# Moving the prompt pooling sums to GpSimd and the layer norm sums into the value projection

## What was changed

The prompt part of the pooling sums goes from VectorE to GpSimd, behind the four copies that GpSimd makes of the tails. There it is 22 instructions in one chain, each waiting for the one before: 10 shifted additions, 4 scalings, 4 short products for the first 16 tokens and 4 subtractions. The sample part stays on VectorE. On TensorE the key projection comes directly behind the input projection, then the transposes of the tails; the pooling matmuls come behind two parts of the value projection, the sums for the mean behind five parts, the sums for the variance behind six. ScalarE's copies take the same order, and parts 6 and 7 of the values are copied behind the square root.

```diff
--- before.py
+++ after.py
@@ -231,8 +231,9 @@
     g += memory_rows(1)
     g += [("ost", j) for j in range(3)]
     g += lin_x("f2", ODD_NORM)
-    g += lin_ss("win1", 12, ODD_NORM) + [("tail1",), ("tail2",)]
-    g += mem_k(1) + [("pw", i) for i in range(4)] + mem_v(1) + [("mu",), ("var",)]
+    v1 = mem_v(1)
+    g += lin_ss("win1", 12, ODD_NORM) + mem_k(1) + [("tail1",), ("tail2",)]
+    g += v1[:2] + [("pw", i) for i in range(4)] + v1[2:5] + [("mu",)] + v1[5:6] + [("var",)] + v1[6:]
     g += lin_x("wout1", CROSS_NORM[1])
     g += cross(1)
     g += [("logit",)] + [("htok", c, j) for c in range(3) for j in range(2)] + [("rank",)]
@@ -760,6 +761,33 @@
             nc.gpsimd.tensor_copy(tl1[:, :, 15:23], us[:, :, :, PST])
             nc.gpsimd.tensor_copy(tl2[:, :, 0:30], gp[:, :, NP:NP + 30])
             nc.gpsimd.tensor_copy(tl2[:, :, 30:38], gs[:, :, :, CK - 1]).then_inc(sem("tail1_ready"), 1)
+            made = [0]
+
+            def pstep(ins):
+
+                made[0] += 1
+                ins.then_inc(sem("pool_chain"), 1)
+                pool.wait_ge(sem("pool_chain"), made[0])
+
+            pool.wait_ge(sem("rows_cleared"), 32)
+            n_up = PST + NP
+            pv = nc.gpsimd
+            for g, win in enumerate(WINDOWS):
+                src, width, lo = up[:, g, :], 1, 0
+                bufs = [w2t, w4t]
+                while width < win:
+                    dst = bufs[0]
+                    pstep(pv.tensor_tensor(dst[:, lo + width:n_up], src[:, lo + width:n_up], src[:, lo:n_up - width], ALU.add))
+                    src, lo, width = dst, lo + width, 2 * width
+                    bufs = bufs[::-1]
+                u_, other = up[:, g, PST:], bufs[0]
+                pstep(pv.tensor_scalar(other[:, PST:], src[:, PST:], 1.0 / win, None, ALU.mult))
+                at = g * (PST + 1)
+                pstep(pv.tensor_tensor(other[:, PST:2 * PST + 1], src[:, PST:2 * PST + 1], const("invcnt")[:, at:at + PST + 1], ALU.mult))
+                pv.tensor_tensor(pooled[:, g, 0:NP], other[:, PST:], u_, ALU.subtract).then_inc(sem("pool_chain"), 1)
+                made[0] += 1
+                pool.wait_ge(sem("pool_chain"), made[0])
+                pool.sem_inc(sem("pooled_p"), 1)
             taken(pool, ("tail2",))
             for dst, src in ((pool_p[0, 0], tok1[0:15, :]), (pool_s[0, :, PST - 1, :], tok1[15:23, :]),
                              (conv_p[0, 0], tok2[0:30, :]), (conv_s[0, :, CK - 2, :], tok2[30:38, :])):
@@ -1268,23 +1296,27 @@
 
 
             linear("win1", 6, [8], h_in, ready=ODD_NORM)
+            memory_k(1)
             pe.wait_ge(sem("tail1_ready"), 1)
             for key, src, n in ((("tail1",), tl1, 23), (("tail2",), tl2, 38)):
                 o = begin(key)
                 for t in range(4):
                     ins = tr(o[0:n, t * P:(t + 1) * P], src[:, t, :], ident)
                 end(key, ins)
-            memory_k(1)
+            tokmajor("xv1", range(2))
             pe.wait_ge(sem("pw_in"), 16)
             pe.wait_ge(sem("pooled"), 4)
+            pe.wait_ge(sem("pooled_p"), 4)
             for g in range(OT):
                 o = begin(("pw", g))
                 end(("pw", g), mm(o[:, 0:T], pw[:, g, :], pooled[:, g, :], start=True, stop=True))
-            tokmajor("xv1")
+            tokmajor("xv1", range(2, 5))
             pe.wait_ge(sem("conv_taps"), OT * (CK - 1))
             sumsq(("mu",), lambda k: mixo[:, OT + k, :], OT, T)
+            tokmajor("xv1", range(5, 6))
             pe.wait_ge(sem("csq_ready"), 1)
             sumsq(("var",), lambda k: csq[:, k, :], OT, T)
+            tokmajor("xv1", range(6, 8))
             pe.wait_ge(sem("conv_act"), 4)
             for g in range(OT):
                 taken(pe, ("pw", g))
@@ -1553,17 +1585,19 @@
                 act.wait_ge(sem("odd_raw"), t + 1)
                 af(mixo[:, OT + t, 0:NP], gp[:, t, 0:NP], ACT.Identity, scale=gain("ccw", t), bias=gain("ccb", t))\
                     .then_inc(sem("ctap0"), 1)
+            memory_k(1)
             for key, dst, n in ((("tail1",), tok1, 23), (("tail2",), tok2, 38)):
                 full(act, key)
                 free(key, af(dst[0:n, :], bank(key)[0:n, :], ACT.Copy))
-            memory_k(1)
+            memory_out("xv1", Vt, range(2))
             for g in range(OT):
                 key = ("pw", g)
                 full(act, key)
                 free(key, af(mixo[:, g, :], bank(key)[:, 0:T], ACT.Copy, scale=gain("pscale", g)))
-            memory_out("xv1", Vt)
+            memory_out("xv1", Vt, range(2, 6))
             full(act, ("var",))
             free(("var",), af(rstd[:], bank(("var",))[:, 0:T], ACT.Sqrt, scale=1.0 / 512, bias=eps[:, 0:1]))
+            memory_out("xv1", Vt, range(6, 8))
             for t in range(OT):
                 act.wait_ge(sem("cnorm"), t + 1)
                 af(mixo[:, OT + t, :], mixo[:, OT + t, :], ACT.Silu, scale=gain("cng", t), bias=gain("cnb", t))\
@@ -2086,23 +2120,9 @@
                 v.tensor_tensor(gs[:, t, :, CK - 1], ga[:, t, NP:T], csq[:, t, NP:T], ALU.mult)
                 v.tensor_tensor(gp[:, t, CK - 1:], ga[:, t, 0:NP], csq[:, t, 0:NP], ALU.mult).then_inc(sem("odd_raw"), 1)
             dve.wait_ge(sem("odd_raw"), 4)
-
             dve.wait_ge(sem("rows_cleared"), 32)
-            n_up = PST + NP
+
             for g, win in enumerate(WINDOWS):
-                src, width, lo = up[:, g, :], 1, 0
-                bufs = [w2t, w4t]
-                while width < win:
-                    dst = bufs[0]
-                    step(v.tensor_tensor(dst[:, lo + width:n_up], src[:, lo + width:n_up], src[:, lo:n_up - width], ALU.add))
-                    src, lo, width = dst, lo + width, 2 * width
-                    bufs = bufs[::-1]
-                u_ = up[:, g, PST:]
-                step(v.scalar_tensor_tensor(out=pooled[:, g, 0:NP], in0=src[:, PST:], scalar=1.0 / win, in1=u_, op0=ALU.mult,
-                                            op1=ALU.subtract))
-                at = g * (PST + 1)
-                step(v.tensor_tensor(prods[:, 0, 0:PST + 1], src[:, PST:2 * PST + 1], const("invcnt")[:, at:at + PST + 1], ALU.mult))
-                step(v.tensor_tensor(pooled[:, g, 0:PST + 1], prods[:, 0, 0:PST + 1], u_[:, 0:PST + 1], ALU.subtract))
                 step(v.tensor_reduce(prods[:, 1, 0:NB], us[:, g, :, PST + 1 - win:PST + 1], AX, ALU.add))
                 v.scalar_tensor_tensor(out=pooled[:, g, NP:T], in0=prods[:, 1, 0:NB], scalar=1.0 / win, in1=us[:, g, :, PST],
                                        op0=ALU.mult, op1=ALU.subtract).then_inc(sem("pooled"), 1)
```

## The program it belongs to

```python
def odd_mixer(h, pos0, pool_st, conv_st, w_in, pool_w, pool_scale, cw, cb, cng, cnb, w_out):
    u, ga, gb = jnp.split(h @ w_in, [POOL_WIDTH, POOL_WIDTH + CONV_WIDTH], axis=-1)
    u_full = jnp.concatenate([pool_st.astype(u.dtype), u], axis=1)
    new_pool = u_full[:, -POOL_STATE:]
    ...
    for gi, w in enumerate(POOL_WINDOWS):     # 2, 4, 8, 16: mean of the last w tokens, minus u
        ...
        cnt = jnp.minimum(pos + 1.0, float(w))[None, :, None]
        parts.append((end[..., sl] - start) / cnt)
    pooled = jnp.concatenate(parts, axis=-1) - u.astype(F32)
    pooled = jnp.einsum('blgc,gcd->blgd', ...) * pool_scale.astype(F32)
    glu = ga * jax.nn.sigmoid(gb)
    g_full = jnp.concatenate([conv_st.astype(glu.dtype), glu], axis=1)
    c = causal_dwconv(g_full, cw, cb).astype(F32)          # 31 taps
    mu = jnp.mean(c, axis=-1, keepdims=True)
    var = jnp.mean(jnp.square(c - mu), axis=-1, keepdims=True)
    c = jax.nn.silu((c - mu) * lax.rsqrt(var + EPS) * cng.astype(F32) + cnb.astype(F32))
    return (jnp.concatenate([pooled, c], axis=-1).astype(h.dtype) @ w_out, new_pool, new_conv)
```

## Where the time went without the edit

| what | value |
| --- | --- |
| median time of the runs | 1691.6 us |
| profiled execution: its time, its span | 1685.52 us, 1683.7 us |
| PE / DVE / POOL busy, share of the span | 92% / 28% / 7% |
| pooling on DVE, prompt and sample part | 853.03 to 863.19 us |
| 120 prompt taps on DVE (480 ns each, a new one every 397 ns) | 868.63 to 916.2 us |
| PE from 856 to 886 us and from 886 to 917 us: busy, granted clock | 29.53 of 30 us at 0.98; 31.00 of 31 us at 1.00 |
| PE from 917 to 930 us: busy, granted clock | 5.08 of 13 us at 0.69 |
| PE from 929 to 933 us: busy, granted clock | 3.59 of 4 us at 0.59 |
| DMA share from 850 to 1010 us; from 1200 to 1640 us | 0.25 to 0.56; 0.97 |

### Profiler output for the unedited kernel

How to read it: one execution, slowest core, us unless ns; L and a number is a source line. 1 busy time by engine, 2 the same in 40 slices (tenths; PEclk the granted TensorE clock), 3 DMA queues, 4 the chain that set the end, 5 groups by cost and what they waited for, 6 DMA issues and landing times.

```text
span 1683.7 us, 30260 instructions
## 1 busy us (share of the span) xinstructions
PE 1540.6 (92%) x13352; PEld 1199.3 (71%) x13352; DVE 469.0 (28%) x1264; ACT 183.3 (11%) x382; POOL 125.5 (7%) x156
## 2 busy tenths in 40 slices
PE   7999989899999999999998999959988998998983
PEld 5886557588765888878877764749658667776771
DVE  3436473530340211141278353230000000000002
ACT  2121012101110100000012210020000000000001
POOL 3003412400010200000000001010000000000001
PEclk9997989799999999999999988969999999999997
DMA  9643543554472795435434336638999999999882
GB/s 279 195 152 88 150 113 107 163 188 169 137 269 100 269 393 181 140 107 167 150 128 150 103 110 237 225 124 303 320 362 360 330 351 359 336 344 369 326 320 87
DMA packets 217321, 368.81 MB, mean 219 GB/s; under 512 B 8883, under 2 KB 134091, under 8 KB 217040
## 3 DMA queue, kind: packets, MB, share of 16 engines
q1 hardware_dynamic: 195112, 292.47, 50.5%
q0 software_dynamic: 19264, 71.22, 12.3%
q10 hardware_dynamic: 2816, 3.15, 0.6%
HBM read 339.12 MB, written 28.49 MB: 218 GB/s over the span
## 4 chain that ended last, share of the span: by engine, by line
PE 88%; DVE 5%; issue 4%; POOL 1%; DMA 1%; ACT 1%; ACTq 0%; POOLq 0%; SPq 0%; DVEq 0%
PE psum L831 29%; PE psum L1369 19%; PE psum L1253 9%; PE psum L1147 7%; PE psum L1387 6%; PE psum L1230 3%; PE psum L1393 3%; DVE ring L2015 1%; PE psum L950 1%; PE psum L968 1%; PE psum L1189 1%; PE psum L1215 1%; PE psum L1181 1%; PE psum L986 1%; PE psum L940 1%
## 5 line engine op out<-in xcount | busy, mean ns | idle before, releaser
L1369 PE MATMUL psum<-arena,ring 128*64 128x96 f32 x7168 | 318.6, 252 | 47.1 <-issue 46.2
L1369 PEld LDWEIGHTS psum<-arena,ring 128*64 128x64 f32 x7168 | 310.7, 141 | 56.9 <-issue 56.8
L831 PE MATMUL psum<-hT,ring 128*128 128x264 f32 x1168 | 270.3, 394 | 2.8 <-issue 1.6
L831 PEld LDWEIGHTS psum<-hT,ring 128*128 128x128 f32 x1168 | 224.6, 193 | 48.3 <-issue 7.5
L831 PE MATMUL psum<-arena,ring 128*128 128x264 f32 x992 | 227.0, 392 | 9.3 <-ACT arena L1569 5.0
L831 PEld LDWEIGHTS psum<-arena,ring 128*128 128x128 f32 x992 | 191.3, 193 | 43.8 <-ACT arena L1569 5.8
L1253 PE MATMUL psum<-hT,ring 128*128 128x264 f32 x704 | 157.0, 386 | 0.0
L1253 PEld LDWEIGHTS psum<-hT,ring 128*128 128x128 f32 x704 | 133.8, 190 | 22.9
L1147 PE MATMUL psum<-ring,arena 128*128 128x256 f32 x512 | 113.7, 382 | 0.0
L2210 DVE TENSOR_TENSOR arena<-arena,psum 128x384 f32<-128x384 f32 (+1 forms) x32 | 16.1, 504 | 348.7 <-PE psum L1369 348.7
L1147 PEld LDWEIGHTS psum<-ring,arena 128*128 128x128 f32 x512 | 97.0, 191 | 19.0 <-issue 6.1
(11 more groups left out here) (390 smaller groups left out, 1047.7 us busy)
## 6 DMA issues: line engine op xcount, KB each, us to landing
ring<-in_moe_w_dram SPq DMA_DIRECT2D x160, 1024.0 KB, 9.2
ring<-in_ffn_w_dram SPq DMA_DIRECT2D x30, 1024.0 KB, 5.4
ring<-in_w_in_even_dram SPq DMA_DIRECT2D x22, 1024.0 KB, 5.3
ring<-in_cache_mem_k_dram POOLq DMA_DIRECT2D x16, 1024.0 KB, 8.3
ring<-in_cache_mem_v_dram POOLq DMA_DIRECT2D x16, 1024.0 KB, 5.5
expert_rows<-arena POOLq DMA_DIRECT2D x1, 9216.0 KB, 47.9
ring<-in_w_out_even_dram SPq DMA_DIRECT2D x8, 1024.0 KB, 5.0
ring<-in_xattn_k_dram SPq DMA_DIRECT2D x8, 1024.0 KB, 4.9
```

The lines of the kernel that those rows point to most:

```text
L831: ins = mm(outs_[m][0:mw, 0:T], wv[:, k, m * mw:(m + 1) * mw], rhs(base + k), start=(base + k == 0), stop=(kc == len(chunks) - 1 and k == ...
L1369: ins = mm(o[c0:c0 + 64, m * CAP:(m + 1) * CAP], wv[:, k, m * P + c0:m * P + c0 + 64], hg[:, h, kh * kn + k, :], start=(kh == 0 and m == 0 ...
```

## Expected

TensorE's matmuls and VectorE's taps were both taken as without slack, then a norm chain. Taps ending near 923 instead of 908.8 put the output projection near 942, 12.5 us later: 1704 us, range 1693 to 1710.

## Timing with the edit

Run time stayed within half a per cent, up by 0.29%.

The changed kernel takes 1695.97 us (median of 22 runs, 1690.85 to 1704.75), the kernel before 1691.45 us (22 runs). The ratio is 1.0029 with a 95% interval of 1.0016 to 1.0041: slower by 4.5 us. The forecast was 1704 us, slower by 12.5 us.

The account below looks back on a forecast made before the run.

Parts of the forecast that it names:

- The wait for the tails: On TensorE, ahead of the tails' transposes: the change removes the 3.51 us wait for GpSimd's tail copies.
- VectorE's saving: On VectorE ahead of the convolution's taps: all pooling but the sample part goes, about 7.4 us of 10.
- GpSimd's hold on the taps: GpSimd's 22 instructions, estimated at 12 us, slow VectorE's two-input convolution instructions: VectorE loses 12 to 16 us.
- The norm's tail: From the mean to the output projection: about 18 us, the Silu standing behind the last value copy and its table load.
- The sign: Whole kernel: slower, as VectorE loses 12 to 16 us and saves 7.4; slower by over 0.5% given 74%.
- Nothing gives it back behind the stage: After the output projection's start: later work hangs on it, so nothing recovers the 12.5 us delay.
- The way to the other side: Rival: VectorE's taps slip between GpSimd's instructions nearly unhindered, time 1689 us; no separate chance given.

## Afterwards

### Why the prediction was right in its sign and wrong in its size

The forecast was 1704 us, 12.5 us slower than before; measured were 1695.97 against 1691.45 us, ratio 1.0029 (1.0016 to 1.0041). **The main cause of the measured outcome** is the new order on TensorE and ScalarE, not the engine that sums. With all value parts put back ahead of the sums for the mean ("the mean"), and the rest of the change left as it is, the kernel took 1684.42 us, 0.9972 of the time before; with the new order and the pooling back on VectorE it took 1696.81 us, 1.0042 of it. Call the stretch from VectorE's copy of the last input projection group to the first matmul of the output projection the stage, and VectorE's 120 instructions of the convolution, on which the mean waits, the taps. The stage takes 78.5 us before, 86.2 with the new order and VectorE's sums, 74.7 with GpSimd's sums and the values ahead of the mean, and 82.7 with the whole change. So the new place of mean and variance costs 7.7 to 8.0 us, and the sums on GpSimd win 3.5 to 3.8 us. The order costs because the mean waits for the taps: TensorE idled 11.84 us there with three of eight value parts undone, did them behind it, and the last Silu came behind the copy of the last of them.

GpSimd's work counts too, but less. With the prompt pooling sums left out altogether and the new order kept, the stage took 77.1 us, 5.7 less than with the change: 4.7 us for the later end of the taps and 1.0 us for the shorter low-clock time. So the hold of GpSimd's sums on VectorE decides whether the new order ends slightly ahead of the kernel before (77.1 us) or behind it (82.7); with the values ahead of the mean the stage is shorter than before with that hold in it.

**The wait for the tails (right, but off the path).** The forecast took the 3.51 us for which TensorE had waited for GpSimd's tail copies off TensorE. They went, but after the change the stage hangs on VectorE's taps, which the wait had not delayed. What TensorE saved there it spent waiting at the mean. With the values ahead of the mean it does count: they ended 60.3 us into the stage and the taps at 61.7, and 3.51 us more would have put the values about 2 us behind the taps (an estimate from these numbers). So the 3.8 us that this kernel wins belong to GpSimd's sums and the earlier key projection together. One row is misread in the forecast: 0.41 us is how long the weight load had been idle, while the taps ended at 916.22 us and the load started 0.05 us later. That taps and values ended together stands.

**VectorE's saving (nearly right).** The forecast took 7.4 us off VectorE. With the pooling sums left out on every engine the taps started 9.5 us into the stage where they had started 17.7 us into it: 8.2 us.

**GpSimd's hold on the taps (the step that failed).** The forecast took one row, a VectorE instruction that ran 1768 ns in place of 484 beside a GpSimd product of 1058 ns, made it the rate for an estimated 12 us of 22 GpSimd instructions, and came to 12 to 16 us (14.2 in its sum, from 908.8 to 923). Measured were 4.7 us. The 22 instructions kept GpSimd busy for 15.3 us, more than estimated, but 6.5 us of that fell ahead of the taps, where VectorE lost only 0.8 us, and beside the taps the rate was under half of the forecast's. So the taps ended 61.7 us into the stage, near 912 us and not near 923; TensorE stood still for 11.84 us and not 20, and the output projection started at 932.64 and not 942. In terms of the stage, the forecast was 8.4 us too long (91.1 against 82.7): 9.5 for the hold and 0.8 for the saving, less 1.9 by which it had the norm's tail too short.

VectorE does lose time to GpSimd, but less than one for one. A cut of the timeline after the change, 861.2 to 862.4 us, shows VectorE's taps beside GpSimd's shifted additions (start, duration, engine, line):

```profile
860.56 2.39 DVE L2142 SCALAR_TENSOR_TENSOR arena<-arena,par 128x256 f32<-128x256 f32 x3
...
861.21 1.46 POOL L780 TENSOR_TENSOR arena<-arena 128x268 f32<-128x268 f32 x2
```

The taps' line in full follows (min/median/max ns, first and last start):

```profile
L2142 DVE SCALAR_TENSOR_TENSOR arena<-arena,par x120: 471/472/951, 860.2 to 911.2; 128x256 f32<-128x256 f32 x120
```

Three taps took 2.39 us there, where three take about 1.3 us undisturbed (a new one every 397 ns, the last 480 ns long), and the longest took 951 ns. GpSimd was busy for 8.85 us beside the taps (860.27 to 870.19 us), and the taps lost 3.9 us (51.49 against 47.59), 0.44 us for each; the remaining 0.8 us of the 4.7 were lost in the sample tokens' work ahead of them. GpSimd lost time as well: its shifted additions took 631 ns at least, 690 in the median and 992 at most, its scalings 872 to 1097. Its chain took 17.4 us (852.83 to 870.19) and nobody waited for it, as the pooling matmuls started at 887.5. The Trainium skill, "SBUF — State Buffer", section "Who interferes with whom", says that a VectorE instruction with two SBUF inputs contends with a GpSimd instruction that reads SBUF. The trace agrees. The same page of the Trainium skill, section "Terms", says of the shared port pair that the loser "fully blocks". That does not contradict a loss that both engines bear: each may wait out single instructions of the other in turn. No run here separates that from a slower pace of both.

**The norm's tail (right in its parts, 2 us too short).** The forecast put about 18 us from mean to output projection, with the Silu behind the last value copy and its table load, and 19 with the low clock (923 to 942). It was 20.94 us. Putting the Silu ahead of the two copies brought it to 17.08 us (912.34 to 929.42) and the whole kernel to 0.9999 of before, which shows 3.9 us for that place. Of the other 3.9 us over the 13.14 of before, most is the clock, by sums: the mean took 1.84 us more and the value part behind it 1.23 us more, with a granted clock of 0.50 (1.2 GHz) over the first 3 us after the 11.84 us of idling and 0.53 over the next 3. The rest, 0.9 us, is that mean, three value parts and variance are longer at the full clock (about 14.0 us, an estimate: 17.08 less those 3.07) than the chain that they cover. With the pooling sums left out TensorE idled 7.16 us and the tail was 19.93 us, 1.0 less, all of it in the value part (3.68 us in place of 4.68). No run held the clock up while it kept the order, so the clock's share is argued from rows, not isolated.

**The sign.** The reason that the forecast gave for "slower" was that the hold is larger than the saving; it is smaller (4.7 against 8.2 us), so that reason was wrong. The sign still does not rest on it: with 4.7 in place of 14.2, and the forecast's own 19 us for the tail, its sum puts the output projection at 932.5 us, 3.1 us later than before, and the measured stage is 4.2 us longer. What the forecast lacked is the comparison with the values left ahead of the mean, which would have shown the deferred parts as the larger cost.

**Nothing gives it back behind the stage (right).** The whole time moved by 4.5 us and the stage by 4.2. The trace even shows losses behind it: the first 160 recorded matmuls from the output projection on took 38.50 us in place of 37.26, for the granted clock was 0.50 and 0.61 in the first two stretches of 3 us and before the change 0.53 and 1.00. A set of transposes in the cross attention took 8.72 us in place of 7.14. With the values first both were back, at 37.47 and 7.14 us. The transposes do not follow the clock of the output projection: with the Silu ahead of the last two value copies its 160 matmuls took 35.60 us, and the transposes still 8.64. All four kernels with the mean among the value parts have 8.64 to 8.72 us there, both kernels with the values ahead of it 7.14; the granted clock in the first 3 us of them was 0.50 in the four and 1.00 in the two. The reason is open.

**The way to the other side.** That the taps would slip by unhindered, at 1689 us, was the rival in the forecast, and its own sum without the hold had the output projection start at 927 us, 2.4 us sooner than before. Without any pooling sums, so without the hold, the stage was 1.4 us shorter than before (77.1 against 78.5), so that sum was right to 1 us. The whole kernel took 1690.58 us, ratio 1.0000 (0.9981 to 1.0020); as it leaves out values on which the experts' load may depend, that time alone does not tell whether this order without the hold would have been faster.

### What to carry to other kernels

Deferring independent matmuls to cover a dependent chain pays only if the chain's head is ready when the engine reaches it; if the head is late, that work belongs ahead of it, so compare the two arrival times as they are after the change. Where an engine takes copies in between, put the work that the next stage waits for ahead of copies that nobody waits for yet. Price a contended resource by total loss over total overlap, for one stretched instruction shows one meeting and not the rate.

### What the runs showed of the hardware that was not expected

- GpSimd work beside two-input VectorE taps cost VectorE 0.44 us per busy us of GpSimd, and that loss repeated exactly: the 120 taps took 51.49 us in the change, with the values first and with the Silu ahead, and 47.59 us both without pooling sums and with them on VectorE.
- A GpSimd scaling of 128x256 float32 with one SBUF input took 872 ns at least, longer than a two-input addition of 128x270 at 631 ns.
- After TensorE had idled 11.84 us its granted clock was 0.50 over the first 3 us of work and 0.53 over the following 3. After 7.16 us of idling the mean took the same 3.89 us, but the value part behind it 3.68 us in place of 4.68. After 15.40 us, with the pooling on VectorE and the new order, it was 3.89 and 4.56 us: more idling did not cost more. After 1.48 us, with the values first, the mean took 2.05 us, as before the change.
